# Turning and normalizing by pieces at the end of a hybrid decoder layer, on eight cores

## The chip, the cores and the metric

The kernel runs on the 8 cores of one Trainium2 chip. Every core runs the same program on other data: core c owns the 128 tokens from 128c on, and computes what it needs of the tokens before them itself. Nothing is exchanged between cores. The metric is the device time in microseconds of the slowest core. Inside a core PE multiplies matrices and turns tiles, DVE works element by element, ACT evaluates functions and copies, POOL does element work in the earlier part, and SP starts the transfers. The engines run side by side and wait for each other on semaphores only.

## The reference

One layer of a decoder, width 1024, 1024 tokens, hidden width 2816, float32, cut to what matters here:

```python
h = modulate(rmsnorm(x, norm1_w), sh1, sc1)
x = x + 0.5 * g1 * swiglu(h, ffn1_w_gu, ffn1_w_down)
h = modulate(rmsnorm(x, norm2_w), sh2, sc2)
q, k, v, z, xbc, dt, gates = split(h @ w_in)
y_att = dilated_mixture_attention(q, k, v) @ w_att_out
y_ssd = rmsnorm(ssd_chunked(...) * silu(z), ssd_norm_w) @ w_ssd_out
merged = sigmoid(gate_att) * y_att + sigmoid(gate_ssd) * y_ssd
x = x + g2 * (merged @ w_mix_out)
h = modulate(rmsnorm(x, norm3_w), sh3, sc3)
g, u = split(h @ ffn2_w_gu)
x = x + 0.5 * g3 * ((silu(g) * u) @ ffn2_w_down)
return rmsnorm(x, final_norm_w)
```

The change touches the part from `merged` on, which a core does for its own 128 tokens alone.

## The kernel before

**Precision.** Every product is made of three matmuls in a reduced format: each operand is split into a `hi` part (a copy in that format, on ACT) and a `lo` part (operand minus `hi`, on DVE here), and PE accumulates lo x hi, hi x lo and hi x hi. So weights need two conversions before PE may use them, and so do activations.

**The last stage.** It is cut into 53 pieces of weights, numbered in `PIECES`. A piece is 1 MB at most: four blocks of 128 rows by 512 columns, or in the down product two blocks of 128 by 1024. Its product takes 12 matmuls 128x128 by 128x512 (4 blocks times 3). Pieces 0 to 3 make the second gate, 4 to 7 the attention output, 8 to 15 the SSD output (8 to 11 its left 512 columns, 12 to 15 the right), 16 to 19 the mixing product (16 and 17 need the first four tiles of the turned `merged`, for the left and the right output half, 18 and 19 need the last four), 20 to 41 gate and up (two pieces for each of 11 tiles of 256 hidden columns), 42 to 52 down (piece 42+j needs hidden tile j).

**How a piece goes through.** SP loads it into one of six raw buffers (`piece_raw`), when DVE has converted the piece that lay there. ACT writes `piece_hi`, one of three, when PE has used the piece three before it (`piece_used`). DVE writes `piece_lo`, one of three. PE waits for that (`piece_lo_vector`). Each engine takes its work in the written order, one loop over the pieces for each: PE multiplies piece p and then does the steps of `tail_work(p)`; ACT and DVE do first what follows a finished product (`product_done`), then their part of `tail_work(p)`, then the conversion of piece p+3.

**Steps.** A step is a turn of tiles through PE and what reads it: `mtr` turns half of `merged` (4 tiles) into mT, `htr` turns the normalized rows `xn` (8 tiles), `hidtr` an activated hidden tile (2 of 128x128). They write PSUM pairs of banks: S (`psS`) and U (`psU`). `DONE`, `READ` and `READ_BEFORE` are the counts of the semaphores of a pair: a step may write when all reads before it are done. `reads_of` says how many reads a step has. The program of the steps is `tail_work`.

**The third norm.** When both halves of x3 (in buffer `xo`) are there, ACT squares them, DVE sums, ACT takes the root, DVE inverts and scales all 1024 columns in one instruction. PE turns eight tiles into the two banks of `psS`; ACT scales and shifts tiles 4 to 7 out of the one bank while DVE does tiles 0 to 3 out of the other. Then ACT writes h3_hi and DVE h3_lo, each by halves. The trace prints h3_hi and h3_lo as `h_hi` and `h_lo`. Piece 20 needs the first half of h3_lo, piece 21 the second.

**The end.** After piece 52 DVE adds the gated down product to x3, for the left and the right 512 columns, ACT squares both, loads the table of the root and takes it, DVE scales and SP stores.

## Time and profile before

| | us |
|---|---|
| median of 3 runs | 1543.09 (1541.6 to 1543.28) |
| the profiled execution | 1543.27 |
| its span, core 6 | 1541.5 |
| spans of the eight cores | 1533.9 to 1541.5 |
| PE busy | 1479.5 (96% of the span) |
| DVE busy | 880.2 (57%) |
| ACT busy | 606.6 (39%) |
| chain that ended last, on PE | 86% |

A span is from the first to the last instruction of a core; the execution's time has 1.8 us more around it. The times of matmuls in a profile overlap: 0.39 us is how long one is in the array, and the distance from start to start is what it costs. The granted clock is the share of full speed (2.4 GHz) at which TensorE may run. An order of time prints the idle time before an instruction in brackets with what ended it; neighbouring instructions of one line are merged, with their count behind the x.

### The profile page before, as it was taken

To read this page: it belongs to the slowest core of one execution; us is meant where nothing else is said; L and a number is where in the kernel's file an instruction comes from. 1 tells how busy PE (TensorE), PEld (TensorE's weight loads), DVE (VectorE), ACT (ScalarE), POOL (GpSimd) and SP (SyncE) were. 2 spreads that over 40 slices of the span, in tenths; PEclk is the share of its full clock that TensorE was granted. 3 is DMA by queue.
4 is the path that set the end of the run, shared out by engine and by line. 5 is a ranking of instruction groups with operands and counts; after the bars stand their busy time and mean duration, and the time that the engine had idled before them with its cause. 6 is when DMAs were issued, how large, how long until landed. Compare 5 with 4: busy or idle time off the path is not lost.

```text
span 1541.5 us, 17469 instructions; the slowest of 8 cores (1533.9 to 1541.5 us)
## 1 busy us (share of the span) xinstructions
PE 1479.5 (96%) x6830; PEld 1208.0 (78%) x6830; DVE 880.2 (57%) x1096; ACT 606.6 (39%) x757; POOL 473.8 (31%) x249
## 2 busy tenths in 40 slices
PE   4999999999999999999999999999999999987997
PEld 2588888888887788888778888888888888765876
DVE  5966566555213654435644333565656656677885
ACT  3643333333334121214542323442534424555664
POOL 0258677766776333334443332000000000000000
PEclk9999999999999999999999999999999999998888
DMA  9437666665225425323311110213132121477892
GB/s 277 144 110 217 183 186 170 189 179 159 80 85 157 151 89 179 104 62 92 112 53 55 41 67 30 96 69 109 69 109 82 69 82 68 148 275 260 283 344 96
DMA packets 55042, 205.54 MB, mean 133 GB/s; under 512 B 6192, under 2 KB 7344, under 8 KB 47920
## 3 DMA queue, kind: packets, MB, share of 16 engines
q1 hardware_dynamic: 54960, 204.42, 42.0%
q8 instruction: 55, 0.90, 0.2%
q14 instruction: 27, 0.22, 0.1%
HBM read 191.81 MB, written 12.58 MB: 133 GB/s over the span
## 4 chain that ended last, share of the span: by engine, by line
PE 86%; DVE 7%; ACT 4%; issue 2%; DMA 1%; POOL 1%; SPq 0%; DVEq 0%; ACTq 0%
PE psG L832 13%; PE psG L834 13%; PE psG L833 13%; PE psG L910 8%; PE psG L912 8%; PE psG L911 8%; PE psS L818 3%; PE psG L1239 2%; PE psG L1241 2%; PE psG L1240 2%; PE psU L1135 2%; PE psU L1063 2%; PE psU L1101 1%; PE psU L1083 1%; DVE piece_lo L2218 1%
## 5 line engine op out<-in xcount | busy, mean ns | idle before, releaser
L832 PE MATMUL psG<-h_hi,w_lo 128*128 128x512 f32 x592 | 246.0, 416 | 1.6 <-DVE w_lo L2043 1.4
L2422 POOL TENSOR_TENSOR w_l<-w_x,w_h 128x1024 fp32r<-128x1024 f32 (+1 forms) x83 | 179.8, 2170 | 177.1 <-ACT w_h L1317 143.7
L910 PE MATMUL psG<-set_hi,w_l 128*128 128x512 f32 x588 | 231.6, 394 | 1.9 <-ACT p L1324 1.2
L834 PE MATMUL psG<-h_hi,w_hi 128*128 128x512 f32 x592 | 231.4, 391 | 0.0
L833 PE MATMUL psG<-h_lo,w_hi 128*128 128x512 f32 x592 | 230.9, 390 | 0.0
L911 PE MATMUL psG<-set_lo,w_h 128*128 128x512 f32 x588 | 228.8, 389 | 0.0
L912 PE MATMUL psG<-set_hi,w_h 128*128 128x512 f32 x588 | 228.8, 389 | 0.0
L2399 POOL TENSOR_TENSOR w_lo<-w_raw,w_hi 128x1024 fp32r<-128x1024 f32 (+1 forms) x46 | 103.3, 2246 | 191.5 <-ACT w_hi L1278 191.5
L1278 ACT ACTIVATE w_hi<-w_raw 128x1024 fp32r<-128x1024 f32 (+1 forms) x69 | 69.5, 1007 | 226.8 <-PE psG L834 210.7
L832 PE MATMUL psG<-hid_hi,w_lo 128*128 128x512 f32 x352 | 140.0, 398 | 1.1 <-DVE hid_lo L1861 1.1
L833 PE MATMUL psG<-hid_lo,w_hi 128*128 128x512 f32 x352 | 139.4, 396 | 0.0
L834 PE MATMUL psG<-hid_hi,w_hi 128*128 128x512 f32 x352 | 139.3, 396 | 0.0
L2218 DVE TENSOR_TENSOR piece_lo<-piece_raw,piece_hi 128x2048 fp32r<-128x2048 f32 (+1 forms) x53 | 119.1, 2251 | 30.8 <-ACT piece_hi L1575 30.8
L832 PEld LDWEIGHTS psG<-h_hi,w_lo 128*128 128x128 f32 x592 | 111.4, 188 | 28.1 <-issue 5.0
L833 PEld LDWEIGHTS psG<-h_lo,w_hi 128*128 128x128 f32 x592 | 111.4, 188 | 25.9 <-issue 5.0
L834 PEld LDWEIGHTS psG<-h_hi,w_hi 128*128 128x128 f32 x592 | 111.1, 188 | 24.2
L910 PEld LDWEIGHTS psG<-set_hi,w_l 128*128 128x128 f32 x588 | 110.5, 188 | 24.8 <-issue 1.6
L912 PEld LDWEIGHTS psG<-set_hi,w_h 128*128 128x128 f32 x588 | 110.4, 188 | 23.2
L911 PEld LDWEIGHTS psG<-set_lo,w_h 128*128 128x128 f32 x588 | 110.5, 188 | 21.7
L1317 ACT ACTIVATE w_h<-w_x 128x1024 fp32r<-128x1024 f32 (+1 forms) x86 | 81.3, 947 | 89.3 <-PE psG L912 76.2
L1575 ACT ACTIVATE piece_hi<-piece_raw 128x2048 fp32r<-128x2048 f32 (+1 forms) x53 | 99.4, 1880 | 27.7 <-PE psG L1241 17.9
L2127 DVE SCALAR_TENSOR_TENSOR act_t<-conv_in,par,act_t 128x1024 f32<-128x1024 f32 x72 | 92.5, 1285 | 2.6
(339 smaller groups left out, 2419.4 us busy)
## 6 DMA issues: line engine op xcount, KB each, us to landing
piece_raw<-in_w_pieces SPq DMA_DIRECT2D x51, 1024.0 KB, 7.5
ada<-in_w_ada SPq DMA_DIRECT2D x56, 512.0 KB, 7.2
w_x<-in_w_gu SPq DMA_DIRECT2D x42, 512.0 KB, 8.6
w_raw<-in_w_win SPq DMA_DIRECT2D x37, 512.0 KB, 3.5
side_raw<-in_w_side SPq DMA_DIRECT2D x24, 512.0 KB, 4.5
hid_raw<-hid_keep SPq DMA_DIRECT2D x22, 512.0 KB, 7.1
ada_start<-in_w_ada SPq DMA_DIRECT2D x16, 512.0 KB, 20.1
w_raw<-in_w_dn SPq DMA_DIRECT2D x16, 512.0 KB, 5.6
```

The costliest lines, as they stand in the source:

```text
L832: mm(out_, w_lo[:, j, k, :], hk[:, half(t)], start=(k == 0), stop=False)
L833: mm(out_, w_hi[:, j, k, :], lk[:, half(t)], start=False, stop=False)
L834: return mm(out_, w_hi[:, j, k, :], hk[:, half(t)], start=False, stop=(k == kt - 1))
L910: mm(out_, wl[:, k], s_hi[j][:, k], start=first, stop=False, skip_group_check=not opens)
L911: mm(out_, wh[:, k], s_lo[j][:, k], start=False, stop=False, skip_group_check=not opens)
L912: ins = mm(out_, wh[:, k], s_hi[j][:, k], start=False, stop=(k == 3), skip_group_check=not opens)
L1317: fn(hi, src, ACT.Copy).then_inc(s_ghi, 1)
L1575: fn(p_hi[p % RING][:, 0:w], p_raw[p % RAW_RING][:, 0:w], ACT.Copy).then_inc(p_hi_done, 1)
L2127: ins = v.scalar_tensor_tensor(dst, src(u), tap, dst, ALU.mult, ALU.add)
L2218: return v.tensor_tensor(dst, src, hi.bitcast(F32), ALU.subtract)
L2399: g.tensor_tensor(w_lo[:, n % 2, 0:kt], w_raw[:, n % 2, 0:kt], w_hi[:, n % 2, 0:kt].bitcast(F32), ALU.subtract).then_inc(w_lo_done, 1)
L2422: g.tensor_tensor(lo, src, hi.bitcast(F32), ALU.subtract).then_inc(s_glo, 1)
```

## The change

Four edits, all in the last stage.

1. The turns of `merged` come one piece later: the first half behind piece 13 (before: 12), the second behind piece 16 (before: 15).
2. The third norm's scale is two instructions of 512 columns. Its turn is two steps of four tiles, `htr` in the first bank of `psS` and `htr2` in the second bank of `psU`. Within each, ACT takes two tiles, then DVE two, then ACT writes that half of h3_hi and DVE that half of h3_lo.
3. The turn of the last hidden tile, 10, comes behind piece 42 (before: behind 41).
4. In piece 52 the six matmuls of the left output columns stand ahead of those of the right, and DVE's last additions wait for their half (`down2_half_done`) instead of the piece.

```diff
-         P_SO + 4: [("mtr", 0)], P_MIX - 1: [("mtr", 1)], P_GU - 1: [("htr", 0)]}.get(p, [])
+         P_SO + 5: [("mtr", 0)], P_MIX: [("mtr", 1)], P_GU - 1: [("htr", 0), ("htr2", 1)]}.get(p, [])
...
-    if R_GU < r < R_DN and p + 1 == used(r):
+    if R_GU < r < R_DN and p + 1 == used(r) and p < P_DN:
         w = w + [("hidtr", r - R_GU - 1)]
-    if p == P_DN - 1:
+    if p == P_DN:
         w = w + [("hidtr", N_GU - 1)]
...
             def htr(s):
                 begin(s)
-                pe.wait_ge(s_xn, 1)
-                turn(s, xn[:], 8)
+                pe.wait_ge(s_xn, s[1] + 1)
+                for t in range(4):
+                    at = (4 * s[1] + t) * P
+                    ins = transpose(turned_bank(s)[:, t * P:(t + 1) * P], xn[:, at:at + P])
+                end(s, ins)
...
+                last = p == NP - 1
+                for x in range(4):
+                    k, u = (k0 + x % 2, x // 2) if last else (k0 + x // 2, x % 2)
...
+                    if last and k == FT - 1:
+                        ins.then_inc(s_dn_done, 1)
+                if not last:
+                    ins.then_inc(p_used, 1)
+                if p == P_DN:
+                    for s in tail_work(p):
+                        steps[s[0]](s)
...
             def htr(s):
 
                 begin(s)
-                for d in range(4, 8):
-                    ins = fn(turned[:, d], psS[:, d * P:(d + 1) * P], ACT.Identity, scale=scale3[:, d:d + 1],
+                u = s[1]
+                for d in (4 * u + 2, 4 * u + 3):
+                    at = (d - 4 * u) * P
+                    ins = fn(turned[:, d], turned_bank(s)[:, at:at + P], ACT.Identity, scale=scale3[:, d:d + 1],
                              bias=mod[:, SH3 + d:SH3 + d + 1])
-                ch.link(ins)
-                act.wait_ge(s_turned, 1)
-                for u in range(2):
-                    fn(h3_hi[:, 4 * u:4 * u + 4], turned[:, 4 * u:4 * u + 4], ACT.Copy).then_inc(s_h3hi, 1)
+                rd(s, ins)
+                act.wait_ge(read_of[PAIR_OF[s[0]]], READ[s])
+                fn(h3_hi[:, 4 * u:4 * u + 4], turned[:, 4 * u:4 * u + 4], ACT.Copy).then_inc(s_h3hi, 1)
...
             def htr(s):
                 begin(s)
-                for d in range(4):
-                    ins = v.tensor_scalar(turned[:, d], psS[:, d * P:(d + 1) * P], scale3[:, d:d + 1],
+                u = s[1]
+                dve.wait_ge(read_of[PAIR_OF[s[0]]], READ_BEFORE[s] + 1)
+                for d in (4 * u, 4 * u + 1):
...
-                if r >= R_AO:
+                if r >= R_DN:
+                    dve.wait_ge(s_dn_done, r - R_DN + 1)
+                elif r >= R_AO:
                     dve.wait_ge(p_used, used(r))
...
-                    v.tensor_scalar(xn[:], x3[:], stat[:, 2:3], None, ALU.mult).then_inc(s_xn, 1)
+                    for k in range(2):
+                        v.tensor_scalar(xn[:, half(k)], x3[:, half(k)], stat[:, 2:3], None, ALU.mult).then_inc(s_xn, 1)
```

What stands in a row on PE at the end of piece 15, before (the two turn rows are the four tiles of the second half of `merged`, and the rows of `mT_lo` and `mT_hi` are piece 16):

```order
L1241 MATMUL psG<-piece_hi_231,yT_hi 128x512
L818 MATMUL psS<-kst,merged 128x128 [waits merged_done,S_read]
L818 MATMUL psS<-kst,merged 128x128 x3
L1239 MATMUL psG<-piece_hi_232,mT_lo 128x512 [waits piece_lo_vector,S_read,bank_read2]
L1240 MATMUL psG<-piece_lo_235,mT_hi 128x512
```

The turn stood ahead of piece 16 and held it. The same place on PE now, from the last matmul of piece 15 on; the line numbers are those of the changed file:

```order
L1249 MATMUL psG<-piece_hi_231,yT_hi 128x512
L1247 MATMUL psG<-piece_hi_232,mT_lo 128x512 [waits piece_lo_vector,S_read,bank_read2]
L1248 MATMUL psG<-piece_lo_235,mT_hi 128x512
...
L1249 MATMUL psG<-piece_hi_232,mT_hi 128x512
L823 MATMUL psS<-kst,merged 128x128 [waits merged_done,S_read]
L823 MATMUL psS<-kst,merged 128x128 x3
L1247 MATMUL psG<-piece_hi_233,mT_lo 128x512 [waits piece_lo_vector,S_read,bank_read3]
```

The 12 matmuls of piece 16 now stand ahead of the turn, and piece 17 behind it. DVE at the third norm, before:

```order
L2320 RECIPROCAL small<-small 128x1 [waits x3_root]
L2360 TENSOR_SCALAR xn<-xo,small 128x1024 [waits dve_chain]
L2245 TENSOR_SCALAR turned<-psS,small,mod 128x128 [waits S_done]
L2245 TENSOR_SCALAR turned<-psS,small,mod 128x128 x3
L2218 TENSOR_TENSOR h_lo<-turned,h_hi 128x512 [waits h3_hi_done] x2
L2218 TENSOR_TENSOR piece_lo_234<-piece_raw_228,piece_hi_231 128x2048 [waits piece_hi_done]
```

DVE waited once for the turn and once for each half of h3_hi. The same place on DVE now, where the last row is the conversion of piece 21 as before:

```order
L2339 RECIPROCAL small<-small 128x1 [waits x3_root]
L2382 TENSOR_SCALAR xn<-xo,small 128x512 [waits dve_chain]
L2382 TENSOR_SCALAR xn<-xo,small 128x512
L2265 TENSOR_SCALAR turned<-psS,small,mod 128x128 [waits S_read,S_done]
L2265 TENSOR_SCALAR turned<-psS,small,mod 128x128
L2235 TENSOR_TENSOR h_lo<-turned,h_hi 128x512 [waits h3_hi_done]
L2265 TENSOR_SCALAR turned<-psU,small,mod 128x128 [waits U_read,U_done]
L2265 TENSOR_SCALAR turned<-psU,small,mod 128x128
L2235 TENSOR_TENSOR h_lo<-turned,h_hi 128x512 [waits h3_hi_done]
L2235 TENSOR_TENSOR piece_lo_234<-piece_raw_228,piece_hi_231 128x2048 [waits piece_hi_done]
```

Scale, tiles and h3_lo come by halves, and each half's tiles wait for ACT's read too (`S_read`, `U_read`). PE at the first down piece, before (the turn rows are hidden tiles 9 and 10):

```order
L818 MATMUL psU<-kst,hid 128x128 [waits hidden_done,U_read]
L818 MATMUL psU<-kst,hid 128x128
L818 MATMUL psU<-kst,hid 128x128 [waits hidden_done,U_read]
L818 MATMUL psU<-kst,hid 128x128
L1256 MATMUL psG<-piece_hi_231,hidT_lo 128x512 [waits piece_lo_vector,U_read,bank_read0,bank_read3]
```

Both turns stood ahead of piece 42. The same place on PE now:

```order
L823 MATMUL psU<-kst,hid 128x128 [waits hidden_done,U_read]
L823 MATMUL psU<-kst,hid 128x128
L1265 MATMUL psG<-piece_hi_231,hidT_lo 128x512 [waits piece_lo_vector,U_read,bank_read0,bank_read3]
L1266 MATMUL psG<-piece_lo_234,hidT_hi 128x512
...
L1267 MATMUL psG<-piece_hi_231,hidT_hi 128x512
L823 MATMUL psU<-kst,hid 128x128 [waits hidden_done,U_read]
L823 MATMUL psU<-kst,hid 128x128
L1265 MATMUL psG<-piece_hi_232,hidT_lo 128x512 [waits U_read,piece_lo_vector]
```

The turn of tile 10 stands behind the 12 matmuls of piece 42, ahead of piece 43.

## Rows read from the trace of the kernel before

**Rows 1.** The cores: span of each, and mean granted clock.

```profile
core 3: 1541.2 us, clock 0.975
core 6: 1541.5 us, clock 0.977
```

**Rows 2.** The page, clock of PE in 40 equal slices, in tenths.

```profile
PEclk9999999999999999999999999999999999998888
```

**Rows 3.** Waits of PE, core 6, 1340 to 1545: total, times, longest.

```profile
PE psG L1239 <- DVE piece_lo L2218: 7.1, 4, 3.4
PE psS L818 <- DVE merged L2337: 4.0, 2, 3.2
PE psS L818 <- DVE xn L2360: 4.0, 1, 4.0
PE psU L818 <- DVE hidT_lo L2218: 2.0, 1, 2.0
```

**Rows 4.** Order of time, PE, core 6: start us, us, engine, line, op.

```profile
1402.88 0.75 PE L818 MATMUL psS<-kst,merged 128*128 128x128 f32 x4 [3.16 <-DVE merged L2337]
1403.28 0.77 PE L1239 MATMUL psG<-piece_hi,mT_lo 128*128 128x512 f32 x1
...
1406.99 0.39 PE L1239 MATMUL psG<-piece_hi,mT_lo 128*128 128x512 f32 x1
...
1415.61 0.39 PE L1241 MATMUL psG<-piece_hi,mT_hi 128*128 128x512 f32 x1
1419.96 1.62 PE L818 MATMUL psS<-kst,xn 128*128 128x128 f32 x8 [3.96 <-DVE xn L2360]
1424.60 0.76 PE L1239 MATMUL psG<-piece_hi,h_lo 128*128 128x512 f32 x1 [3.03 <-issue]
...
1436.37 0.43 PE L1239 MATMUL psG<-piece_hi,h_lo 128*128 128x512 f32 x1
...
1438.47 0.43 PE L1241 MATMUL psG<-piece_hi,h_hi 128*128 128x512 f32 x1
```

**Rows 5.** Stretches of core 6: length, busy by engine, PEclk, DMA share, GB/s.

```profile
1391.00:1399.00 8.00, 8.00 (x38) 6.67 (x38) 7.13 (x4) 6.23 (x4) 0.00 (x0) 1.00 0.97 286
1424.60:1430.30 5.70, 5.70 (x14) 4.44 (x15) 4.91 (x3) 1.64 (x2) 0.00 (x0) 0.50 0.32 102
1436.00:1451.10 15.10, 15.10 (x62) 12.48 (x61) 12.70 (x10) 10.57 (x9) 0.00 (x0) 0.81 0.94 296
1473.20:1480.20 7.00, 7.00 (x33) 5.76 (x32) 6.23 (x5) 4.76 (x5) 0.00 (x0) 1.00 1.00 345
1498.80:1502.20 3.40, 3.40 (x9) 2.65 (x9) 1.82 (x2) 1.97 (x2) 0.00 (x0) 0.50 0.92 364
```

**Rows 6.** A stretch of core 3, same columns.

```profile
1431.90:1495.50 63.60, 63.60 (x253) 52.79 (x252) 51.69 (x40) 42.84 (x38) 0.00 (x0) 0.81 0.95 319
```

**Rows 7.** Order of time, DVE, core 6.

```profile
1399.05 2.29 DVE L2218 TENSOR_TENSOR piece_lo<-piece_raw,piece_hi 128x2048 fp32r<-128x2048 f32 x1 [0.42 <-ACT piece_hi L1575]
...
1419.06 0.75 DVE L2360 TENSOR_SCALAR xn<-xo,small 128x1024 f32<-128x1024 f32 x1
1421.62 1.36 DVE L2245 TENSOR_SCALAR turned<-psS,small,mod 128x128 f32<-128x128 f32 x4 [1.80 <-PE psS L818]
1423.81 1.29 DVE L2218 TENSOR_TENSOR h_lo<-turned,h_hi 128x512 fp32r<-128x512 f32 x2 [0.83 <-ACT h_hi L1558]
...
1532.27 0.69 DVE L2355 TENSOR_TENSOR y_mix<-psG,gate_row 128x512 f32<-128x512 f32 x1 [4.08 <-PE psG L1258]
```

**Rows 8.** Order of time, ACT, core 6.

```profile
1403.73 0.60 ACT L1547 ACTIVATE mT_hi<-psS 128x512 fp32r<-128x512 f32 x1 [4.71 <-PE psS L818]
1404.22 1.91 ACT L1575 ACTIVATE piece_hi<-piece_raw 128x2048 fp32r<-128x2048 f32 x1
...
1421.61 1.50 ACT L1553 ACTIVATE turned<-psS,mod,small 128x128 f32<-128x128 f32 x4 [2.79 <-PE psS L818]
1423.15 1.15 ACT L1558 ACTIVATE h_hi<-turned 128x512 fp32r<-128x512 f32 x2
```

More of the change, by code:

```diff
@@ L304, in reads_of @@
         return 1 if step[1] % 3 == 2 else 2
[L305 removed]
+    return {"ptr": 2, "otr": 2, "mtr": 2, "hidtr": 2, "htr": 2, "htr2": 2}.get(step[0], 1)
 STEPS = [s for n in range(N_DT, NB) for q in range(4) for s in side_work(n, q)]
[L309 removed]
+STEPS += [s for p in range(P_DN + 1) for s in tail_work(p)]
 DONE, READ_BEFORE, READ = {}, {}, {}
@@ L560, in flat, with turned_bank @@
             return x.rearrange("p a b -> p (a b)")
+        def turned_bank(step):
+            return psU[:, 512:1024] if step[1] else psS[:, 0:512]
         def own_block(step):
@@ L1707, in _ @@
                     piece(p + RING)
+            run(tail_work(P_DN))
             for p in range(P_DN + RING, NP):
@@ L2377, in _ @@
                         piece(later + RING)
+            run(tail_work(P_DN))
             for p in range(P_DN + RING, NP):
```

41 lines of the change are left out of this document (19 added, 22 removed).

## The prediction

> **What bounds the kernel now.** I read the cores first, then the clock line of the page, then the waits of PE in the last 200 us, and last the order in time of PE, DVE and ACT around each of those waits. The two latest cores, 3 and 6, end within 0.3 us of each other [rows 1]; the change has to shorten both, and I work on core 6, the one profiled. PE is at nine tenths or more nearly everywhere and at full granted clock until the last tenth of the span, where the clock line falls to eight tenths [rows 2]. So PE sets the end, and what can be won here is PE idle time, time that PE spends at a low clock after idling, and the tail behind the last matmul. From 1340 us on PE waits 4.0 us in two waits for `merged` (one of 3.2, so the other is 0.8), 4.0 us for `xn`, 3.0 us in front of the first gate/up matmul, and 2.0 us for `hidT_lo`, behind which the last activated tile is turned [rows 3]. The 7.1 us for `piece_lo` in the same rows lie ahead of the edit and stay.
>
> Each long wait has a second price. The 12 matmuls of a piece start 0.227 us apart at full clock (1406.99 to 1415.61 is 38 intervals), but behind the wait for `merged` nine intervals take 3.71 us, 1403.28 to 1406.99, where full clock needs 2.04 [rows 4]. Behind the wait for the last tile the granted clock is 0.50 (the 1.2 GHz level of 2.4) for 3.4 us [rows 5]. Behind the wait for `merged` the interval rises to about 0.43 us; at 0.43, 3.4 us hold 8 matmuls, each 0.20 late, 1.6 us. Behind the wait for `xn` PE is at 0.50 for 5.7 us from the first gate/up matmul on [rows 5]. There is a third level: at granted 0.81 the interval is 0.2625 us (1436.37 to 1438.47, eight intervals [rows 4]), 16% longer than 0.227. Core 6 is there for stretches of 15.1 us with 7.0 us of full clock between [rows 5], core 3 for 63.6 us without a break [rows 6].
>
> **Mixed rows turned one piece later.** Before, the second half of `merged` is turned straight after the last SSD-output piece (15), and the first mixing piece (16) queues behind it, though it needs only the first half. Now piece 16 stands ahead of the turn. PE fills 12 x 0.227 = 2.72 us of the 3.16 us wait, leaving 0.44. When `merged` is ready doesn't move against PE: DVE finishes it behind the conversion of piece 17 (1399.05 plus 2.29 [rows 7]), and that conversion follows ACT, which follows PE. With a wait of 0.4 us I take no fall to 1.2 GHz, since after the 0.8 us wait at the other turn the granted clock is 1.00 throughout [rows 5]; that gives back 3.71 - 2.04 = 1.67 us. The first half's turn, moved likewise, hides its 0.8 us wholly. What now depends on the late turn is piece 18, the first that reads the second half: it needs the ACT copy (0.60 [rows 8]) and the DVE residue (as `h_lo`, 1.29 for two [rows 7]), and piece 17, 2.72 us, covers 0.75 us of turning, both, and hand-over. The conversions queued behind those two steps (pieces 18 and 19, 1.91 us on ACT and 2.29 on DVE each) stay ahead of PE by some tenths. At the end of the mixing the DVE queue, not PE, is late: two conversions and the 1.33 us of the first half's epilogue stand before the second half's. By laying the durations out in a row I find 0.3 us of wait there. Sum: 0.80 + 2.72 + 1.67 - 0.3 = 4.9 us. If the slow stretch stays, 3.2; if DVE costs nothing, 5.2.
>
> **Third norm by halves.** Before, from the start of `xn` (1419.06) to the first gate/up matmul (1424.60) 5.54 us pass [rows 4, 7]: scale 0.75, eight turns 1.62, four tiles each on ACT and DVE at the same time (1.50 and 1.36), `h_hi`, `h_lo`, hand-over [rows 7, 8]. Now the first half needs: half a scale, unseen here, between 0.38 (half of 0.75) and 0.75, I take 0.45, nearer the half since the rest is length; hand-over 0.15; four turns, 0.75 in the trace [rows 4], up to 1.1 at the low clock (four tiles at the 0.2 of eight, plus the first); two tiles on ACT 0.75 and then two on DVE 0.68, one after the other now, because DVE waits until ACT has read the bank; one `h_hi` 0.6; one `h_lo` 0.65; six hand-overs, 0.3. That is 4.3 to 4.7 us. I take a gain of 1.0; the ends are 0.3 and 1.3. The second half runs behind: ACT's two tiles start beside DVE's `h_lo`, so its `h_lo` is ready 2.1 us later, and PE has 12 x 0.427 = 5.1 us of piece 20 at the low clock (2.7 at full clock) before it needs it. Conversion 21 is queued on DVE behind the second half; at the low clock it is in time, at full clock PE would wait 1.5 us for it, so a clock that recovers early brings little here. The psU bank of the second half has been read long before.
>
> **Last activated tile behind a down piece.** Before, the turn of tile 10 waits 2.04 us, because DVE converts piece 43 before it multiplies the tile, and piece 42, which needs tile 0 only, stands behind it. Now piece 42 goes first, 2.72 us, and covers the whole wait. Its weights are converted already, and its two banks were read out long ago. Without an idle PE the 3.4 us at 0.50 go as well: 2.0 + 1.6 = 3.6 us. If the clock falls all the same, 2.0. On ACT and DVE the conversion of piece 44 moves ahead of tile 10's copy and residue; PE needs that tile only in piece 52, and piece 44 becomes ready sooner. The ends are 2.0 and 3.7.
>
> **Last piece by halves of the output.** Its 12 matmuls are the same, ordered so that the left 512 columns end six matmuls earlier, 6 x 0.227 = 1.36 us. DVE's first two epilogue steps (0.69 each, from 1532.27 on [rows 7], 1.33 us to the start of the second half's) then run under PE. Everything behind them, squares, table load, root, last scale, comes 1.3 us earlier; between 1.0 and 1.4. The one instruction more, on DVE (the second half scale), is in the norm's sum. SP's loads move with the conversions that free their buffers, none is moved past another, and no wait of PE or ACT in this stretch is on a load.
>
> **What the clock takes back.** The terms add up to 4.9 + 1.0 + 3.6 + 1.3 = 10.8 us. But idle and 1.2 GHz time is also what delays the next stretch at 0.81. Core 6 shows 7.0 us of full clock between two such stretches when PE is dense [rows 5]. One more stretch of 15.1 us holds 57 matmuls and costs 57 x 0.036 = 2.1 us. I expect half of one in mixing and gate/up and the start of one in the down pieces, 1.6 us together; the ends are 0 and the case below. Core 3, already at 0.81 for its whole gate/up part, can lose only in the rest. Net 9.2 us.
>
> **The rivals.** *The low clock is held.* If dense PE keeps core 6 at 0.81 as core 3 is for 63.6 us [rows 6], all full-clock time left behind 1424 us (some 34 us by stretches like the 7.0) becomes 16% longer, 5.5 us; with the 8 recovered matmuls of the down part 5.8. That gives 10.8 - 5.8 = 5.0 us faster, 1538.3. For it: core 3; against it: core 6 in the same execution. This is also what the Trainium skill says, "TensorE: Matmul & The Clock Gate", section "Seeing it yourself": a current limit takes a whole die to 13/16 of the clock under dense matmuls of several cores and holds it while the load lasts. By that rule the time is this rival's; core 3's rows agree, core 6's returns to 1.00 do not. *The waits form again*: the mixing conversions on DVE and ACT lose their few tenths of lead, PE stops twice for `piece_lo` as it does in the 7.1 us of [rows 3], and the clock falls once. That takes back 1.3 + 1.7 us: 6.2 us faster, 1537.1. *Slower than before*: PE doesn't leave the 1.2 GHz level after the norm. The place is the start of gate/up, where idle, eight turns, idle and matmuls follow; two shorter pauses could look worse to the chip than one. A microsecond more at that level costs 1 - 0.227/0.427 = 0.47 us. From 20 us more the gain is gone, from 26 us on it is slower by over 0.2%; with 30 us it gives 1548.1. Against it: the longest fall in these rows ends 5.7 us behind the first matmul, and the page's clock line shows no slice below eight tenths. *The edit does nothing* on the path would need PE's order to be changed at compile time, and each engine's list shows the moves.
>
> **How the numbers follow.** The profiled execution took 1543.3 us, its span is 1541.5, and the median is 1543.1; I make the sum against 1543.3: 1543.3 - 9.2 = 1534.1. Chances: this forecast 0.71, the clock held 0.13, waits again 0.10, slower 0.03, and 0.03 that clock and waits together leave it within 0.2%. The forecast's own range is 1530.9 (nothing taken back, and 1.6 us less at the low clock after the norm) to 1537. The 8 in 10 range is 1531.0 to 1538.4, which takes in both faster rivals at their centres. A difference under 0.2%, about 3.1 us, can hardly be told from none; faster 0.93, same 0.04, slower 0.03.
>
> **What would show it.** Right: no wait of PE over 0.6 us for `merged`; granted clock 1.00 in the first mixing piece and in pieces 42 and 43; under 4.9 us from the first half scale to the first gate/up matmul; DVE's first epilogue starting before the last matmul; the last-tile wait gone. Wrong: a PE wait for `piece_lo` in the mixing, 0.50 after 1495 us, or core 6 at 0.81 for 60 us at a stretch. The prediction fails as a whole if the slowest core ends late for something ahead of 1390 us.

## The result, and the profile after

The changed kernel takes 1534.44 us (median of 10 runs, lowest 1532.31), the kernel before 1543.05 us in the same comparison (10 runs, 1541.27 to 1545.57). The ratio of the two is 0.9941, with a 95% interval of 0.9931 to 0.9952: faster by about 9.1 us, where 9.2 was predicted. Executions in which the cores of one die or both fell to a far lower granted clock (two of these ten, at 1655 and 1663 us) count in the medians, but not in the ratios. The profiled execution took 1533.86 us with a span of 1532.1.

First the cores of the changed kernel, which answer to [rows 1].

```profile
core 2: 1532.1 us, clock 0.976
core 3: 1531.7 us, clock 0.975
...
core 6: 1529.7 us, clock 0.977
```

The slowest core of this execution is no longer 6 but 2. Core 6 gained 11.8 us of span, core 3 only 9.5, core 2 only 3.7 (1535.8 before). Second the waits of PE on core 2 from 1340 us on, answering to [rows 3]: total, times, longest.

```profile
PE psG L1247 <- DVE piece_lo L2235: 7.1, 4, 3.4
PE psS L823 <- DVE xn L2382: 3.6, 1, 3.6
PE psG L1247 <- issue: 2.3, 1, 2.3
```

The waits for `merged` and for `hidT_lo` are gone (4.0 and 2.0 on core 6 before, 3.5 and 1.9 on core 2 itself), the one for `xn` lost 0.3 to 0.4 and the one behind its turn 0.7. The 7.1 ahead of the edit stayed. PE's order in time shows the two moved turns, the norm's turn in two banks, and the clock beside them (start us, us, engine, line, op):

```profile
1400.25 0.43 PE L1249 MATMUL psG<-piece_hi,mT_hi 128*128 128x512 f32 x1
1400.51 0.70 PE L823 MATMUL psS<-kst,merged 128*128 128x128 f32 x4
1400.94 0.53 PE L1247 MATMUL psG<-piece_hi,mT_lo 128*128 128x512 f32 x1
...
1414.25 0.94 PE L823 MATMUL psS<-kst,xn 128*128 128x128 f32 x4 [3.60 <-DVE xn L2382]
1414.98 1.06 PE L823 MATMUL psU<-kst,xn 128*128 128x128 f32 x4
1418.36 0.76 PE L1247 MATMUL psG<-piece_hi,h_lo 128*128 128x512 f32 x1 [2.32 <-issue]
...
1493.80 0.43 PE L1267 MATMUL psG<-piece_hi,hidT_hi 128*128 128x512 f32 x1
1494.07 0.43 PE L823 MATMUL psU<-kst,hid 128*128 128x128 f32 x2
1494.23 0.53 PE L1265 MATMUL psG<-piece_hi,hidT_lo 128*128 128x512 f32 x1
```

Neither the late turn of `merged` at 1400.51 nor the turn of tile 10 at 1494.07 has a wait in front of it. The matmuls around both follow each other every 0.26 us: that is the 0.81 level. DVE on the same core (same columns) gives the third norm from its first half scale to the last half's `h_lo`, and then the two early epilogues of the last piece:

```profile
1413.62 0.88 DVE L2382 TENSOR_SCALAR xn<-xo,small 128x512 f32<-128x512 f32 x2
1416.14 0.73 DVE L2265 TENSOR_SCALAR turned<-psS,small,mod 128x128 f32<-128x128 f32 x2 [1.64 <-ACT turned L1570]
1417.57 0.69 DVE L2235 TENSOR_TENSOR h_lo<-turned,h_hi 128x512 fp32r<-128x512 f32 x1 [0.70 <-ACT h_hi L1574]
...
1522.75 0.69 DVE L2376 TENSOR_TENSOR y_mix<-psG,gate_row 128x512 f32<-128x512 f32 x1 [2.49 <-PE psG L1267]
1523.48 0.69 DVE L2377 TENSOR_TENSOR xo<-xo,y_mix 128x512 f32<-128x512 f32 x1
1524.11 0.69 DVE L2376 TENSOR_TENSOR y_mix<-psG,gate_row 128x512 f32<-128x512 f32 x1
```

From 1413.62 to the first gate/up matmul at 1418.36 are 4.74 us (before, 5.87 on this core and 5.54 on core 6). A half scale costs 0.44 (0.88 for two). The first `y_mix` starts at 1522.75, while PE works until 1523.68 + 0.39. Last the clock, in stretches of the changed kernel on core 2 (columns as in [rows 5]), then one of core 3:

```profile
1384.20:1412.10 27.90, 26.46 (x105) 21.71 (x104) 24.51 (x19) 17.04 (x12) 0.00 (x0) 0.81 0.94 314
...
1428.20:1511.50 83.30, 83.30 (x330) 69.11 (x329) 67.50 (x47) 54.83 (x48) 0.00 (x0) 0.81 0.93 311
```

```profile
1428.10:1511.80 83.70, 83.70 (x331) 69.49 (x330) 67.43 (x48) 55.37 (x47) 0.00 (x0) 0.81 0.93 304
```

Before, core 3 was at 0.81 for 63.6 us [rows 6]; now it stays there for 83.7. The mixing pieces of core 2 lie wholly at 0.81 too.

To see where the time went, I cut each core's last stage at points that both kernels have: the first of the four matmuls of the last `diag` row (`psS<-diag`, in the SSD output; everything edited lies behind it), the last mixing matmul, the start of the `xn` scale, the first and last gate/up matmul, the last down matmul, the end. The numbers are us, read from the order in time of each core; the last column is the time at 0.81 from the row's turn to the last mixing matmul, in gate/up and from the first down matmul to the last. The 3.4 to 3.5 us from the last mixing matmul to the scale have no column.

```
                 row to   xn to    gate/up  last g/u   last down  row to   time at 0.81
                 mixing   gate/up           to down    to end     end
before, core 6    35.80    5.54     70.86    36.38      9.65      161.7     0 / 45.5 / 15.2
after,  core 6    31.95    4.60     69.84    32.66      8.32      150.8    15.1 / 45.2 / 15.3
before, core 3    37.45    5.87     72.72    36.06      9.67      165.2    19.3 / 63.7 / 12.8
after,  core 3    33.17    4.90     72.77    33.47      8.61      156.3    24.3 / 61.5 / 21.8
before, core 2    36.92    5.87     72.38    34.63      9.65      162.8    14.4 / 59.5 / 14.2
after,  core 2    33.41    4.74     72.03    33.29      8.38      155.3    26.2 / 62.5 / 20.8
```

The mean over all eight cores of the last stage goes from 162.5 to 153.5 us, 9.0 less, but the cores differ: 6.6 us on core 0, 7.5 on core 2, 8.9 on core 3, 10.9 on core 6. So the total is right, but the core I worked on did better than 9.2 and another one decides. That it is core 2 here comes in part from ahead of the edits: its `diag` row starts at 1376.8 us, 3.9 later than before. In the eight executions that count in the ratio the slowest core is 3 or 7 (three times each), 2 or 6 (once each). Every microsecond more at 0.81 costs 1 - 0.227/0.2625 = 0.135 us: core 6 has 14.9 us more of it (2.0 us), core 3 11.8 (1.6 us), core 2 21.4 (2.9 us).

### The profile page after: what moved, and what is told of

Same layout as the page of the kernel before. It is cut to its first block, busy times and chain, and to the rows that moved or that the text cites. A ratio compares the mean times of both kernels' runs of the same rounds, so it can differ in the third digit from the quotient of the medians.

```text
span 1532.1 us, 17471 instructions; the slowest of 8 cores (1524.1 to 1532.1 us)
## 1 busy us (share of the span) xinstructions
PE 1477.9 (96%) x6830; PEld 1208.4 (79%) x6830; DVE 883.4 (58%) x1097; ACT 607.9 (40%) x757; POOL 474.6 (31%) x249
## 4 chain that ended last, share of the span: by engine, by line
PE 87%; DVE 6%; ACT 3%; DMA 2%; issue 1%; SPq 0%; DVEq 0%; ACTq 0%
PE psG L837 13%; PE psG L839 13%; PE psG L838 13%; PE psG L915 8%; PE psG L917 8%; PE psG L916 8%; PE psS L823 3%; PE psG L1247 2%; PE psG L1248 2%; PE psG L1249 2%; PE psU L1140 2%; PE psU L1068 2%; PE psU L1106 1%; PE psU L1088 1%; PE psU L1039 1%
## 5 line engine op out<-in xcount | busy, mean ns | idle before, releaser
L2445 POOL TENSOR_TENSOR w_l<-w_x,w_h 128x1024 fp32r<-128x1024 f32 (+1 forms) x83 | 179.9, 2170 | 176.0 <-ACT w_h L1332 143.2
```

The source lines that it names most:

```text
L2445: g.tensor_tensor(lo, src, hi.bitcast(F32), ALU.subtract).then_inc(s_glo, 1)
```

## The experiments

Three comparisons follow. Each ran on another chip than the kernel above, and on those chips the 0.81 level is absent, or (on the first of them) comes and goes. Without it the mean granted clock is 0.99 instead of 0.977, and the kernel before takes 1528 to 1536 us. The changed kernel itself ran on the second of these chips only. So times are compared only within one comparison, and otherwise stages. Stage times of these runs, means over the eight cores (of `u1_turns` over cores 0 to 5; the 3.4 to 3.5 us from the last mixing matmul to the `xn` scale, alike in all, have no column):

```
                        row to   xn to    gate/up  last g/u  last down  row to
                        mixing   gate/up           to down   to end     end
first  u1_turns          35.9     4.69     64.4     31.10     8.34      147.9
       u2_norm           30.6     5.76     63.9     30.90     8.41      143.0
       u3_tile           30.6     4.66     64.2     33.09     8.34      144.3
       u4_down_halves    30.6     4.89     64.5     31.26     9.67      144.3
second r1_before         36.0     5.32     63.9     33.97     9.67      152.3
       r2_after          30.6     4.83     64.4     32.49     8.34      144.1
       n1_two_banks      30.6     3.94     64.4     32.25     8.61      143.2
       c1_both           30.6     3.94     64.4     32.59     7.50      142.5
third  f1_fill           35.7     5.68     64.0     33.26     9.70      151.7
       h2_half_load      30.6     4.89     64.4     30.44     8.38      142.2
       r7_after          30.6     4.83     64.3     30.44     8.37      142.0
       c2_all            30.6     3.99     64.4     30.62     7.60      140.7
```

### One part of the change undone at a time

The theory is that of the prediction: four separate terms. The rival is that a part's gain is given back behind it.

**u1_turns**: both turns of `merged` where they were.

```diff
-         P_SO + 5: [("mtr", 0)], P_MIX: [("mtr", 1)],
+         P_SO + 4: [("mtr", 0)], P_MIX - 1: [("mtr", 1)],
```

> The changed kernel with edit 1 undone: both turns of the mixed rows stand where they stood before. Theory A (each edit removes its own wait and the low-clock stretch behind it, and the 0.81 level takes part of it back): PE waits again for merged, 3.9 us on the latest cores, and the mixing starts with some 3 us at 0.50; 4.9 us lost, about 1 us of it given back by less time at 0.81, so some 1538.3 us. Theory B (time at 0.81 has nothing to do with the idle time removed): the whole 4.9 us are lost, 1539.3, and the time at 0.81 before the gate/up part stays 24 to 27 us on cores 0 to 3. By A it falls to about 15 to 20 us there.

Measured: 1535.57 us, ratio 0.9967 (0.9937 to 0.9996). In most executions of this kernel (9 of the 10 in the ratio) and of the one before (10 of 12) two to six cores fell to the 0.81 level, so the median mixes two conditions. The three other kernels of this comparison show the level in 2 of 17; whether edit 1, which they have and these two lack, has a part in that was not tested. Of this kernel the one execution with all cores above 0.985 took 1523.87 us, where `u2_norm`, `u3_tile` and `u4_down_halves` have medians of 1519.7, 1520.3 and 1521.2 in executions of that kind, and the kernel before 1529.4 and 1529.7. The stage is clearer. On core 1 PE's waits are back:

```profile
PE psG L1247 <- DVE piece_lo L2235: 7.1, 4, 3.4
PE psS L823 <- DVE merged L2358: 4.0, 2, 3.2
PE psS L823 <- DVE xn L2382: 3.7, 1, 3.7
```

and the stretch from the row's turn to the last mixing matmul takes 35.9 us on average against 30.6 in the other three, 3.4 us of it at 0.50 (on core 4 6.8). This part is worth 5.1 us where no 0.81 interferes (35.72 on core 1, against 30.58 on the same core of `u3_tile`), close to my upper end. The 0.3 us that I charged for DVE at the end of the mixing isn't there; from the last mixing matmul to the `xn` scale it is 3.45 us before and 3.44 after.

The same run holds, by chance, the price of the clock. Its cores:

```profile
core 5: 1515.3 us, clock 0.993
core 6: 1533.6 us, clock 0.978
core 7: 1530.4 us, clock 0.979
```

Cores 6 and 7 were at 0.81 for 65.4 and 61.9 us of the gate/up part and for the whole down part, and took 159.9 and 159.3 us for the stage, the six others 146.8 to 148.8. Same program, same execution: some 12 us for the clock level alone.

**u2_norm**: the third norm in one piece, eight turns in one step into the two banks of `psS`. Scale, turn and reads go back with this line:

```diff
...
-P_GU - 1: [("htr", 0), ("htr2", 1)]}
+P_GU - 1: [("htr", 0)]}
...
```

> The changed kernel with edit 2 undone: the third norm is scaled at once and its eight tiles turned in one step. Theory A: 5.87 us from the start of the scale to the first gate/up matmul again, against 4.8, so 1.0 us slower than the changed kernel, 1535.4 us, and nothing else moves. Theory B (a shorter norm only moves PE's start inside the stretch at 0.50, so that the gate/up part takes longer by as much): no difference, 1534.4, and a gate/up part shorter by about 1 us than the changed kernel's.

Measured: 1519.77 us, ratio 0.9869 (0.9834 to 0.9903; the kernel before is slowed by 0.81 here). From `xn` to gate/up 5.87 us on seven cores against 4.89 in `u4_down_halves`: the term of 1.0 is exact. But the whole stage is 143.0 us on average, less than in the kernels that have the edit (144.3 and 144.3, though each lacks another part). Gate/up is 0.5 us shorter than in `u4_down_halves`, since less of it lies at 1.2 GHz: 4.3 us on core 1, against 5.5 on core 1 of the changed kernel on the next chip. Counted from the `xn` scale, that is 5.87 + 4.3 = 10.2 and 4.89 + 5.5 = 10.4 us: the fall ends at about the same time, and a PE that starts earlier spends more matmuls in it. The down part is 0.36 us shorter, and ACT waits less there for weights to land (1.6 to 6.1 us a core, against 3.6 to 8.1). So undoing this part cost the end nothing that I can show, and the rival holds for it.

**u3_tile**: tile 10 turned ahead of piece 42.

```diff
-    if p == P_DN:
+    if p == P_DN - 1:
```

> The changed kernel with edit 3 undone: the last hidden tile is turned ahead of the first down piece again. Theory A: PE waits 2.0 us there, is at 0.50 for 3.4 us behind it, 3.6 us lost; but the down part of cores 0 to 3 goes back from 21 to 26 us at 0.81 to 12 to 14, which returns 1 to 1.3 us: 1536.8. Theory B: 3.6 us lost and the time at 0.81 unchanged, 1538.0.

Measured: 1521.0 us, ratio 0.9887 (0.9844 to 0.993). The wait for `hidT_lo` is back with 2.4 us, but there is no stretch at 0.50 behind it on any core. From the last gate/up to the last down matmul 33.09 us, in `u2_norm` and `u4_down_halves` 30.90 and 31.26. So 2 us, not 3.6, and the down part behind the wait runs without a halt on all cores (29.80 us, which is 132 matmuls at 0.227 less one interval), where the kernels without the wait show 30.1 to 31.7. Something holds these back. The waits of ACT on core 6 name it. This is `u3_tile`:

```profile
ACT piece_hi L1591 <- DMA piece_raw<-in_w_pieces: 1.4, 2, 0.9
```

And this, on the same core, `u4_down_halves`, which has the turn behind piece 42:

```profile
ACT piece_hi L1590 <- DMA piece_raw<-in_w_pieces: 8.1, 9, 1.6
```

Without the wait for `hidT_lo` ACT waits 8.1 us for weights to land, with it 1.4.

**u4_down_halves**: the last piece in the old order.

```diff
-                last = p == NP - 1
+                last = False
...
-                    dve.wait_ge(s_dn_done, r - R_DN + 1)
+                    dve.wait_ge(p_used, used(r))
```

> The changed kernel with edit 4 undone: the last piece goes block by block and DVE waits for all of it. Theory A: 9.65 us again from the last matmul's start to the end against 8.3, so 1.3 us slower than the changed kernel, 1535.7, with no other stretch changed. Theory B (some of it was hidden by the stores or the table load): less than 0.7 us.

Measured: 1521.24 us, ratio 0.989 (0.9849 to 0.993); from the last matmul to the end 9.67 us against 8.34 to 8.41: the term is 1.3, on every core.

### Both kernels again, and two shorter chains

**r1_before** is the kernel before, unchanged.

> The kernel before, unchanged, for a trace on the same chip as the changed kernel's. Theory A (the edits' own terms hold on any chip, and the 0.81 level only takes a part back where a chip shows it): the stretches of waiting are as in the first trace, 2.9 us from the last gate/up matmul to the first down matmul, 24 us from the gate row's turn to the first mixing matmul, 5.87 through the norm, 9.65 behind the last matmul. Theory C (on a chip without the 0.81 level the transfers bound the pieces): the down part takes about 29.8 us, since the 2 us pause lets the transfers catch up, and ACT waits for loads under 1 us.

Measured: 1531.52 us, ratio 0.9997 (0.9988 to 1.0007) to itself. It holds the cleanest test of the second price of a wait. Behind the same wait for `hidT_lo`, cores 1, 4, 5 and 7 fall to 0.50 for 3.4 us, and cores 0, 2, 3 and 6 don't. PE of core 4:

```profile
1487.26 0.44 PE L818 MATMUL psU<-kst,hid 128*128 128x128 f32 x2 [2.65 <-DVE hidT_lo L2218]
...
1488.95 0.63 PE L1258 MATMUL psG<-piece_hi,hidT_hi 128*128 128x512 f32 x1
1489.38 0.63 PE L1256 MATMUL psG<-piece_hi,hidT_lo 128*128 128x512 f32 x1
```

PE of core 6, at the same place:

```profile
1483.53 0.44 PE L818 MATMUL psU<-kst,hid 128*128 128x128 f32 x2 [2.42 <-DVE hidT_lo L2218]
...
1485.21 0.39 PE L1256 MATMUL psG<-piece_hi,hidT_lo 128*128 128x512 f32 x1
1485.43 0.39 PE L1257 MATMUL psG<-piece_lo,hidT_hi 128*128 128x512 f32 x1
```

The down matmuls take 31.39 to 31.44 us on the first four and 29.79 to 29.82 on the others: 1.6 us for the fall, as worked out in the prediction. But such a wait brings it on some cores only, and its length doesn't settle which: core 1 falls after 2.4 us, core 6 doesn't. (Core 4 waits 2.6 us and core 7 3.1, the others 2.4.)

**r2_after** is the changed kernel on this chip.

> The changed kernel, unchanged, on the same chip as the kernel before. Theory A: 10.8 us less than the kernel before from the gate row's turn to the end if the chip shows no 0.81 level, 7.5 to 9.5 if it does, and the time likewise. Theory C: without the 0.81 level the down part takes 30.3 to 31.2 us instead of 29.8, ACT waits 5 to 7 us for piece_raw, and the gain is 8.5 to 9.5 us there too: what the clock takes on the one chip, the transfers take on the other.

Measured: 1522.64 us, ratio 0.9946 (0.9933 to 0.9959), by the ratio 8.3 us faster. Nothing is at 0.81 here, so by my working all 10.8 should have come. The stage gives 152.3 - 144.1 = 8.2: 5.3 in the mixing, 0.0 from the norm (0.5 in front of gate/up, given back in it), 1.5 in the down part, 1.3 at the end. Most of what is missing lies in the down part: from the last gate/up to the last down matmul 31.6 to 34.0 us instead of the 30.4 that 0.37, a dense 132 matmuls and the turn of tile 10 would take. PE of core 2 waits again for `piece_lo` there, and ACT for the weights themselves. ACT's waits on core 6:

```profile
ACT piece_hi L1591 <- DMA piece_raw<-in_w_pieces: 10.7, 11, 2.7
```

The same as a piece of its order in time:

```profile
1491.92 1.92 ACT L1591 ACTIVATE piece_hi<-piece_raw 128x2048 fp32r<-128x2048 f32 x1 [1.47 <-DMA piece_raw<-in_w_pieces]
1494.70 1.92 ACT L1591 ACTIVATE piece_hi<-piece_raw 128x2048 fp32r<-128x2048 f32 x1 [0.86 <-DMA piece_raw<-in_w_pieces]
1499.32 1.92 ACT L1591 ACTIVATE piece_hi<-piece_raw 128x2048 fp32r<-128x2048 f32 x1 [2.71 <-DMA piece_raw<-in_w_pieces]
```

All eight cores wait so, 7.1 to 10.7 us in all; before, three of eight do, 0.8 to 1.8 us. The DMA issues from 1460 to 1510 us, with the median time to landing, on core 6 here:

```profile
piece_raw<-in_w_pieces SPq DMA_DIRECT2D x11, 1024.0 KB, 14.5
```

And of the changed kernel on the first chip, core 2, same window:

```profile
piece_raw<-in_w_pieces SPq DMA_DIRECT2D x13, 1024.0 KB, 7.1
```

A load lands 14.5 us after its issue here (13.3 to 14.5 over the cores) and 7.1 there (6.4 to 8.7).

The loads are not slower here; they queue. From 30 us behind the first gate/up matmul to the last, the DMA engines are busy 0.99 to 1.00 of the time on both chips and bring 336 and 337 GB/s a core (means over the eight cores), which is 3.11 us for a piece of 1.05 MB. At full clock PE multiplies a piece in 2.72 us, at 0.81 in 3.15: here the loads fall behind with every piece, there they keep up.

An estimate in terms of the buffers says the same. A raw buffer is free again when DVE has converted it, and six are in the ring: six pieces at 2.72 us are 16.3 us, of which ACT's and DVE's conversions (1.91 and 2.29) hold it for 4.2. That leaves about 12.1 us to land, less than the 13.3 to 14.5 measured. At 0.81 a piece takes 12 x 0.2625 = 3.15 us and 14.7 are left, twice the 7.1 measured there.

**n1_two_banks** tests what the norm's half still waited for: DVE's two tiles stood behind ACT's two, because one bank held all four. Two tiles go into each of two banks, and DVE needs ACT's read no more.

```diff
-            return psU[:, 512:1024] if step[1] else psS[:, 0:512]
+            return psU if step[1] else psS
...
+                    to = 512 * (t // 2) + P * (t % 2)
-                    ins = transpose(turned_bank(s)[:, t * P:(t + 1) * P], xn[:, at:at + P])
+                    ins = transpose(turned_bank(s)[:, to:to + P], xn[:, at:at + P])
...
-                    at = (d - 4 * u) * P
+                    at = 512 + (d - 4 * u - 2) * P
...
-                dve.wait_ge(read_of[PAIR_OF[s[0]]], READ_BEFORE[s] + 1)
```

> The changed kernel with each half of the third norm turned into two banks: tiles 0 and 1 of the half in the first, 2 and 3 in the second, so that DVE and ACT read at the same time as they did before the change. Theory A: the two 0.7 us reads stood one behind the other in the changed kernel; the way from the scale to the first gate/up matmul falls from 4.4 to 4.9 us to 3.8 to 4.2, and the time by 0.6 to 0.7 us against the changed kernel. Rival: the turns of the second half on PE or the h_hi copy are what the first matmul waits for, and nothing moves.

Measured: 1521.1 us, ratio 0.9937 (0.9923 to 0.9951). DVE's tiles now start 0.88 us after its scale, where they stood 1.64 behind it:

```profile
1411.58 0.73 DVE L2265 TENSOR_SCALAR turned<-psS,small,mod 128x128 f32<-128x128 f32 x2 [0.88 <-PE psS L823]
```

From `xn` to gate/up 4.05 us on most cores, 0.84 less than `r2_after`. The mean of the stage is 0.9 less (144.1 to 143.2), but the intervals of the two ratios overlap, so the time shows no gain. The end is 0.3 us longer: in the three kernels with two banks DVE pauses 0.27 us in front of its last scale on every core, and nothing here shows why.

**c1_both** is that and one activation more, of the root's function on a small unused tile, behind ACT's last conversion, so that the table is loaded before the last sum of squares is there.

```diff
+            fn(rden[:, 0:1], eps_col, ACT.Sqrt)
```

> As the kernel with two banks, and ACT takes a root of a constant right behind its last piece, so that the table of the root is loaded while PE works on the last pieces instead of behind the squares. Theory A: the load of 1.28 us leaves the end of the chain, about 1.1 us less from the last matmul to the end (8.3 to 7.2), 1.8 us less than the changed kernel in all. Rival: the squares need another table, the load comes twice and nothing is won.

Measured: 1522.46 us, ratio 0.9938 (0.9924 to 0.9952). From the last matmul to the end 7.46 to 7.64 us (8.34 in `r2_after`, 8.61 in `n1_two_banks`), since ACT goes from the squares to the root without the load. ACT's order in time, of the changed kernel on the first chip, core 2:

```profile
1526.10 0.19 ACT L1729 ACTIVATION_READ_ACCUMULATOR sqr<-xo 128x1 f32 x1
1526.30 1.28 ACT L1731 ACT_TABLE_LOAD   x1
1527.60 0.29 ACT L1731 ACTIVATE small<-small 128x1 f32<-128x1 f32 x1
```

And of this one, core 2:

```profile
1508.60 0.19 ACT L1731 ACTIVATION_READ_ACCUMULATOR sqr<-xo 128x1 f32 x1
1509.01 0.29 ACT L1733 ACTIVATE small<-small 128x1 f32<-128x1 f32 x1 [0.22 <-DVE small L2336]
```

Against `r2_after` the two gains are 1.7 us together, and the mean of the whole stage shows 1.6 of it (144.1 to 142.5). The total doesn't: it goes by the slowest core, and the down part differs by 1.3 us from core to core (31.9 to 33.2).

### The wait filled, and the transfers relieved

**f1_fill** tests the clock's price without the reordering. It is the kernel before with eight unused matmuls, written to a free bank, in the gap ahead of tile 10's turn.

```diff
+                    if s == ("hidtr", N_GU - 1):
+                        pe.wait_ge(p_lo_dve, P_DN + 1)
+                        for _ in range(FILL):
+                            mm(psU[:, 512:1024], hidT_hi[:, 0, :], p_hi[P_DN % RING][:, 0:512], start=True, stop=True)
```

> The kernel before with eight matmuls 128x512 on PE whose result nobody reads, put into the 2 to 2.4 us in which PE waits to turn the last hidden tile. Theory A (PE's idle time causes the stretch at 0.50 behind it): the way from the last gate/up matmul to the first down matmul keeps its 2.9 to 3.3 us, and no core shows 0.50 in the down part, where four of eight of the kernel before did, each 1.6 us longer; up to 1.6 us less on the cores that had it. Rival (the low clock comes with the change of work, or with the phase of something else): some cores still show 3.4 us at 0.50.

Measured: 1530.42 us, ratio 0.999 (0.998 to 1.0). PE on core 4, at the place of the wait:

```profile
1480.20 2.09 PE L1248 MATMUL psU<-piece_hi,hidT_hi 128*128 128x512 f32 x8
1482.86 0.44 PE L819 MATMUL psU<-kst,hid 128*128 128x128 f32 x2 [0.58 <-DVE hidT_lo L2223]
```

No core is at 0.50 in the down part, where four of eight are in `r1_before` and seven of eight in the first trace of the kernel before. From the last gate/up to the last down matmul all cores take 33.0 to 33.5 us (in `r1_before` 33.0 to 35.3). That fits a fall that belongs to the idle PE, at a mean price of 0.7 us. This run alone doesn't show it, since in `u3_tile` the wait is not filled and no core falls either. Taken together, 11 of 24 cores are at 0.50 behind the unfilled wait (three traces), none of 8 behind the filled one, and none of 80 in the ten traces in which the turn of tile 10 stands behind piece 42. The total moves by 0.1%, too little to tell from nothing, as fewer cores pay it.

**h2_half_load** loads only half the columns of pieces 22 to 41 (the gate/up weights behind the first two pieces), and computes with what the buffers held in the rest. What it leaves out is the traffic; every instruction of the engines is there.

```diff
-                w = width(p)
+                w = width(p) // 2 if P_GU + 2 <= p < P_DN else width(p)
```

> The changed kernel, but SP loads only the first half of the columns of the gate/up pieces from the second gate/up tile on (22 to 41); the other half of each buffer keeps older weights, so the output is not the reference's. Theory C (on a chip without the 0.81 level the transfers hold the down part up): no wait of ACT for piece_raw, the down part takes 29.8 to 29.9 us on every core instead of 31.2 to 33.6, and the whole is 10.5 to 11 us faster than the kernel before. Rival (DVE or ACT, whose queues edit 3 lengthens, hold it up): the down part stays over 31 us. On a chip with the 0.81 level: as the changed kernel.

Measured: 1521.79 us in all (ratio 0.9923, 0.9909 to 0.9938). From the last gate/up to the last down matmul 30.44 us on average, 30.4 to 30.5 on all cores; ACT has no wait for a load left. The changed kernel did not run on this chip; it had 32.49 us there on the chip of `r2_after`.

**r7_after** changes no traffic. It gives the ring a seventh raw buffer from piece 24 on, in the space of `yT_hi`, which is dead by then.

```diff
+    return p % RAW_RING if p < 24 else (p - 25) % 7
...
+                if p == 24:
+                    sp.wait_ge(p_used, 16)
+                elif p > 24:
+                    sp.wait_ge(p_lo_dve, p - 6)
```

> The changed kernel with a seventh raw buffer for pieces, used from piece 24 on, in the space of the turned SSD output that nobody reads any more. Theory C: the pause at the norm then lets one more piece of 1 MB arrive, worth 2.9 us of transfers; the down part takes 30 to 30.5 us instead of 31.2 to 33.6 and the kernel is 1.5 to 2 us faster than the changed kernel, 10.5 to 11 faster than before. If the transfers lack more than that, the wait only comes later and the gain is under 1 us.

Measured: 1519.6 us (median of the three executions in the ratio, 1518.59 to 1520.74), ratio 0.9918 (0.9901 to 0.9935). Again 30.4 to 30.5 us on all cores. ACT's waits for `piece_hi` on core 6:

```profile
ACT piece_hi L1602 <- PE psG L1260: 11.2, 16, 1.9
...
ACT piece_hi L1602 <- PE psG L1278: 5.4, 7, 0.8
```

Both are for PE to free a converted buffer. The loads' landing there:

```profile
piece_raw<-in_w_pieces SPq DMA_DIRECT2D x8, 1024.0 KB, 12.6
```

A load still takes 12.6 us (12.2 to 14.5 over the cores), but no engine of this core waits for it: seven pieces leave 7 x 2.72 - 4.2 = 14.8 us. What the seventh buffer adds is a reserve. Core 6, the first 30 us of gate/up and the rest of it (columns as in [rows 5]), in `r2_after`:

```profile
1413.00:1443.00 30.00, 30.00 (x123) 24.43 (x124) 26.40 (x20) 22.69 (x19) 0.00 (x0) 0.91 0.82 265
1443.00:1477.60 34.60, 34.60 (x159) 28.44 (x159) 31.74 (x25) 26.36 (x25) 0.00 (x0) 1.00 1.00 336
```

And with seven buffers:

```profile
1410.30:1440.30 30.00, 29.99 (x126) 24.56 (x127) 26.86 (x21) 22.91 (x19) 0.00 (x0) 0.93 0.96 324
1440.30:1474.30 34.00, 34.00 (x157) 27.95 (x156) 31.59 (x25) 26.32 (x24) 0.00 (x0) 1.00 1.00 342
```

Early in gate/up the DMA engines go on loading into the extra buffer, 307 against 263 GB/s over 30 us in the mean of the eight cores, 1.3 MB or about one piece. Behind that they are busy all the time in both kernels, at the same rate, and PE still uses pieces faster. The reserve lasts to the end, with little left: on cores 0, 4 and 5 ACT already waits 1.8 to 2.6 us for loads, though PE doesn't.

With half the traffic or with one buffer more the down part is the same 2.05 us shorter than in `r2_after` (32.49 to 30.44). That difference is one between two chips; but both edits touch the loads alone, ACT's waits for loads go with it, and so the transfers were what held the down part of the changed kernel.

**c2_all** puts the seven buffers, the two banks and the early table load together.

> Seven raw buffers, the norm's halves in two banks each, and the table of the root loaded ahead. Theory: 0.8 us from the norm, 0.9 from the table and 1.5 to 2 from the buffer beyond the changed kernel, 12 to 13 us faster than before. If the transfers are the bound over the whole of gate/up and down, only the table's 0.9 us come on top of the changed kernel with seven buffers.

Measured: 1518.86 us (1517.71 to 1520.5), ratio 0.9914 (0.99 to 0.9927), against 1532.74 of the kernel before. Its median is the lowest of all: 13.9 us below the median of the kernel before; the ratio of the runs gives 0.86%, some 13. It adds to `r7_after` 1.3 us by stages (142.0 to 140.7); the intervals of the two ratios overlap. A PE that starts gate/up 0.8 us earlier meets the loads again: on core 3 ACT waits 4.9 us for them, and the down part takes 31.69 us where most cores have 30.4.

## Why the prediction was right, and where it wasn't

**The total.** 9.1 us against 9.2 is closer than the working deserves. The gains of the cores in the last stage range from 6.6 to 10.9 us, and errors of one to two microseconds on single cores, named below, cancel in it. That part of it is luck.

**The mixed rows, 4.9 us.** Right, and in the clean case 5.1 (`u1_turns`) to 5.3 (`r2_after`), at the upper end of 5.2: both waits and the 1.67 of the low clock came back, and the 0.3 us charged for DVE's queue wasn't owed. The 0.4 us that should remain in front of the late turn do (0.4 for `merged` in `r2_after`), and no stretch at 0.50 follows, as assumed. On the cores at 0.81 there is no wait at all, since piece 16 is longer there. Of the checks I named, "granted clock 1.00 in the first mixing piece" failed: the piece lies at 0.81 on cores 2, 3 and 6. Pieces 42 and 43 are at 1.00 on core 6 and at 0.81 on cores 2 and 3.

**The third norm, 1.0 us.** The chain is as worked out: 4.74 us on core 2 of the first chip, 4.89 (on a few cores 4.43) on the other chips, the forecast being 4.3 to 4.7 and under 4.9. I let the 1.0 us pass whole to the end. On the first chip it did: in the mean of the eight cores 5.73 to 4.75 us, and gate/up is not longer for it (71.4 to 71.2). On the chips without 0.81 it did not: a first gate/up matmul that starts sooner sits longer at 1.2 GHz there, and in `u2_norm` the down part behind, where the others wait for loads, is shorter by the rest. On the first chip the stretch at 0.50 in gate/up is shorter than before on five cores and longer on three; on core 6 it fell from 5.9 to 3.2 us, 2.7 x 0.47 = 1.3 us by the price in the prediction, where its gate/up part gained 1.0.

**The last tile, 3.6 us.** Right on core 6 (36.38 to 32.66, 3.7 us) and for the reason given: 0.227 against 0.427 us a matmul for 3.4 us is 1.6 us, measured between cores of one execution in `r1_before`. The assumption that the fall always comes missed: seven of eight cores of the first trace, four of eight of the second chip, none in `u3_tile`. Core 2 had none before and won only 1.3 us there.

**The last piece, 1.3 us.** Right, 1.33 on core 6 (9.65 to 8.32) and 1.3 on every chip on which it was compared.

**What the clock takes back, 1.6 us.** The size was near, 1.6 on core 3 and 2.0 on core 6, but the place was not. I put half a stretch of 0.81 into mixing and gate/up and a start of one into the down part. Ahead of the last mixing matmul the time at 0.81 rose from 8.8 to 20.2 us in the mean of the cores, in gate/up it stayed at 53. On core 6 a whole stretch appeared ahead of the last mixing matmul, and gate/up didn't change. The cores of die 0 did what the rival "the low clock is held" describes: core 3 at 0.81 for 83.7 us without a break, cores 0 to 2 for about as long. Core 2 pays 2.9 us for it. The rule of the Trainium skill that I weighed ("TensorE: Matmul & The Clock Gate", "Seeing it yourself": a whole die held at 13/16 while the load lasts) agrees with these cores, and again not with core 6, which returns to full clock between stretches of 15.1 us, nor with the two chips on which eight cores run the same matmuls and none is at 0.81. It cost no more than forecast because core 3 was held already in gate/up, as the prediction notes; that another core could overtake core 6 I didn't see, since I followed core 6 alone.

**What the forecast didn't contain.** "No wait of PE or ACT in this stretch is on a load" was read from a trace in which 0.81 slows PE, and it was used as if it held for a denser PE as well. On the chip of `r2_after`, with nothing at 0.81, it fails, and the loads take back 2.05 us. So the 9.1 us of one chip and the 8.3 of the other are different subtractions from the same 10.8: the clock on one, the loads and the norm's microsecond on the other.

**What stays open.** Why one chip shows the 0.81 level in every execution, one in some and two in none wasn't tested. The parts were undone one by one only where it is mostly absent, so their separate worth on the first chip rests on stage times, and the changed kernel is missing from the comparison in which they were undone. The ratios of the first comparison are wide, because the kernel before changed level between its runs. Whether the seventh buffer helps on a chip at 0.81 wasn't run; nothing waits for loads there.

## What to carry to other kernels

A wait of the busiest engine has a second price where a stretch of low clock can follow it: read both from the trace, per core, and expect it on some cores only. Before adding up gains, ask what a denser engine meets next, and hold the time in which PE uses a piece of weights at full clock (2.72 us here) against the time in which the loads bring one when the DMA engines are busy throughout (3.11 us). Where the loads are slower, one more buffer gives only what it can fill while PE pauses, and a trace in which nobody waits for a load doesn't show how near it is. Compare stages of all cores within one comparison, as a level of the clock that comes and goes is worth as much as all the edits.

## What the runs showed of the hardware

- The level at 0.81 doesn't follow from the program alone: present on all cores of one chip (1534.4 us for the changed kernel), absent on two others (1522.6 us), and on a fourth on two to six cores in 19 of 22 executions of two kernels and in 2 of 17 of three others. Within one execution of `u1_turns` it made 12 us in the last stage.
- With all eight cores loading and the DMA engines busy throughout, a core gets 332 to 341 GB/s (means of the cores over the later part of gate/up, seven kernels), with or without the 0.81 level. A 1 MB load of the changed kernel lands in 6.4 to 8.7 us on the chip at 0.81 and in 13.3 to 14.5 us on the chip without it: the faster PE asks for more than that rate, and the loads queue.
- A PE idle for 1.9 to 3.1 us is followed by a stretch of 3.4 us at 1.2 GHz on seven, four or none of eight cores, in three traces.
